# FFN weight casts in the modulation stage instead of the first projection stage

## The edit

`phase_mod` gets the 32 steps: three float32 and three bfloat16 buffers, the load of step s+1 issued ahead of the `ada_w` block of step s, and the cast and store of step s behind it. The casts rotate over GpSimd, VectorE, GpSimd and ScalarE. Steps 24 to 31 have no `ada_w` block. `phaseA0` loses its steps and their buffers.

```diff
         mod = sbt(K, ph, [128, 48, 2], F32)
         abT = sbt(K, ph, [128, 48], F32)
         nw = sbt(K, ph, [128, 8], F32)
-        for l in range(2):
+        fins = sbrot(K, ph, 3, [128, FH], F32)
+        fouts = sbrot(K, ph, 3, [128, FH], BF16)
+        engs = Rot(["pool", "dve", "pool", "act"])
+        wcl = [(l, m, nm, kc) for l in range(2) for m, nm in ((0, "ffn_wg"), (1, "ffn_wu")) for kc in range(KC)]
+        wst = {}
+
+        def w_load(i):
+            l, m, nm, kc = wcl[i]
+            a = fins.next()
+            S.D("sp", a.t[:, :], K.inp[nm][l][kc * 128:(kc + 1) * 128, :], [], [a.r])
+            wst[i] = a
+
+        def w_cast_store(i):
+            l, m, nm, kc = wcl[i]
+            a = wst.pop(i)
+            b = fouts.next()
+            e = engs.next()
+            if e == "act":
+                S.I("act", "copy", [a.r], [b.r], out=b.t[:, :], in_=a.t[:, :])
+            else:
+                S.I(e, "tensor_copy", [a.r], [b.r], out=b.t[:, :], in_=a.t[:, :])
+            S.D("sp", K.WGb[l][m][kc * 128:(kc + 1) * 128, :], b.t[:, :], [b.r], [K.R_WG[l][m][kc]])
+
+        def m_block(i):
+            l, cb = divmod(i, 12)
             awv = K.inp["ada_w"][l].rearrange("(kc p) n -> p kc n", p=128)
-            for cb in range(12):
-                aw = awts.next()
-                S.D("sp", aw.t[:, :, :], awv[:, :, cb * 512:(cb + 1) * 512], [], [aw.r])
-                ps, rps = bank(K)
-                for kc in range(KC):
-                    S.I("pe", "matmul", [aw.r, csil.r], [rps], ps[0:2, 0:512], lhsT=csil.t[:, kc, :], rhs=aw.t[:, kc, :], start=(kc == 0), stop=(kc == KC - 1))
-                if cb % 2:
-                    S.I("act", "copy", [rps], [modrow.r], out=modrow.t[0:2, cb * 512:(cb + 1) * 512], in_=ps[0:2, 0:512])
-                else:
-                    S.I("dve", "tensor_copy", [rps], [modrow.r], out=modrow.t[0:2, cb * 512:(cb + 1) * 512], in_=ps[0:2, 0:512])
+            aw = awts.next()
+            S.D("sp", aw.t[:, :, :], awv[:, :, cb * 512:(cb + 1) * 512], [], [aw.r])
+            ps, rps = bank(K)
+            for kc in range(KC):
+                S.I("pe", "matmul", [aw.r, csil.r], [rps], ps[0:2, 0:512], lhsT=csil.t[:, kc, :], rhs=aw.t[:, kc, :], start=(kc == 0), stop=(kc == KC - 1))
+            if cb % 2:
+                S.I("act", "copy", [rps], [modrow.r], out=modrow.t[0:2, cb * 512:(cb + 1) * 512], in_=ps[0:2, 0:512])
+            else:
+                S.I("dve", "tensor_copy", [rps], [modrow.r], out=modrow.t[0:2, cb * 512:(cb + 1) * 512], in_=ps[0:2, 0:512])
+            if cb == 11:
+                m_final(l)
+
+        def m_final(l):
             mp, rmp = bank(K)
             for j in range(48):
                 S.I("pe", "transpose", [modrow.r, K.ident.r], [rmp], out=mp[:, 2 * j:2 * j + 2], in_=modrow.t[0:2, j * 128:(j + 1) * 128], identity=K.ident.t[0:2, 0:2])
@@ -259,6 +286,14 @@
                         scalar=1.0, in1=nw.t[:, :], op0=ALU.add, op1=ALU.mult)
                     S.I("dve", "tensor_copy", [mod.r], [K.modr], out=M[b].t[:, :, j], in_=mod.t[:, off:off + 8, j])
                     S.I("dve", "tensor_copy", [mod.r], [K.modr], out=M[g].t[:, :, j], in_=mod.t[:, off + 16:off + 24, j])
+        NW = len(wcl)
+        w_load(0)
+        for step in range(NW):
+            if step + 1 < NW:
+                w_load(step + 1)
+            if step < 24:
+                m_block(step)
+            w_cast_store(step)
         S.flush()
 
 
@@ -319,19 +354,6 @@
         gts = sbrot(K, ph, 2, [128, 512], F32)
         xts = sbrot(K, ph, 2, [128, 8, 512], F32)
         xins = sbrot(K, ph, 3, [128, 1024], F32)
-        fins = sbrot(K, ph, 2, [128, FH], F32)
-        fouts = sbrot(K, ph, 2, [128, FH], BF16)
-        wcl = [(l, m, nm, kc) for l in range(2) for m, nm in ((0, "ffn_wg"), (1, "ffn_wu")) for kc in range(KC)]
-
-        def wcast_step():
-            if not wcl:
-                return
-            l, m, nm, kc = wcl.pop(0)
-            a, b = fins.next(), fouts.next()
-            S.D("sp", a.t[:, :], K.inp[nm][l][kc * 128:(kc + 1) * 128, :], [], [a.r])
-            S.I("pool", "tensor_copy", [a.r], [b.r], out=b.t[:, :], in_=a.t[:, :])
-            S.D("sp", K.WGb[l][m][kc * 128:(kc + 1) * 128, :], b.t[:, :], [b.r], [K.R_WG[l][m][kc]])
-
         sqs = sbrot(K, ph, 2, [128, 8, 512], BF16)
         rstds = sbrot(K, ph, 2, [128, 512], F32)
         tmps = sbrot(K, ph, 2, [128, 512], F32)
@@ -370,8 +392,6 @@
             S.D("sp", K.XT[:, :, t0:t0 + n], xt.t[:, :, :n], [xt.r], blkres(K.R_XT, t0, n))
             norm_mod(K, S, xt, n, M["Am"], M["Bm"], j, hT, tmps, sq, rstd)
             yield
-            for _ in range(4):
-                wcast_step()
             qo, ko, ao = qos.next(), kos.next(), aos.next()
             for ci in list(range(4)) + list(range(8, 16)):
                 ps, rps = bank(K)
@@ -425,7 +445,6 @@
                 pend.pop(0)()
             S.D("sp", K.MIX[:, 0:4, t0:t0 + n], ao.t[:, :, :n], [ao.r], blkres(K.R_MIXa, t0, n))
         gens = [tile(t) for t in range(9)]
-
         next(gens[0])
         for t in range(9):
             next(gens[t])
@@ -433,8 +452,6 @@
                 next(gens[t + 1])
             for _ in gens[t]:
                 pass
-        while wcl:
-            wcast_step()
         S.flush()
```

## The program it belongs to

```python
# x (8, 4096, 1024), ctx (8, 256, 1024), c (8, 1024); all inputs float32
# ada_w (2, 1024, 6144), ffn_w_gate and ffn_w_up (2, 1024, 2816)
silu_c, silu_cc = jax.nn.silu(c), jax.nn.silu(c_ctx)
for i in range(2):
    mod = (silu_c @ ada_w[i] + ada_b[i])[:, None, :]
    mod_c = (silu_cc @ ada_w[i] + ada_b[i])[None, None, :]
    sh_m, sc_m, g_m, sh_f, sc_f, g_f = jnp.split(mod, 6, axis=-1)
    h = modulate(rmsnorm(x, norm_mix_w[i]), sh_m, sc_m)
    ...   # mixer of the layer: y
    x = x + g_m * y
    h = modulate(rmsnorm(x, norm_ffn_w[i]), sh_f, sc_f)
    x = x + g_f * ((jax.nn.silu(h @ ffn_w_gate[i]) * (h @ ffn_w_up[i])) @ ffn_w_down[i])
    ...   # the same for ctx, in layer 0 only
return rmsnorm(x, final_norm_w)
```

## The kernel as it stood

| | before |
|---|---|
| time, median of 3 (lowest to highest) | 6056.9 us (6051.48 to 6061.73) |
| the profiled execution, its time | 6060.02 us |
| its span, slowest core (all cores) | 6058.5 us (6014.1 to 6058.5) |
| TensorE, matmul busy over the span | 4099.2 us (68%) |
| DMA over the span | 628.15 MB, mean 104 GB/s |
| GpSimd casts of the FFN weights | 32, mean 2534 ns |
| TensorE waits for x, 190 to 1340 us | 247.1 us, 16 times (and 32.0 us once for ctx) |
| SyncE queue waits for GpSimd, 190 to 1340 us | 356.0 us, 32 times |
| load of `ffn_wg`, issue to landing | 1408 KB, median 7.8 us |
| load of `ada_w`, issue to landing | 2048 KB, median 10.7 us |

### Its profile

One profiled execution on the slowest core, in us unless ns is written; L12 is line 12 of the kernel. 1 busy time (PEld: TensorE's weight loads), 2 busy tenths in 40 slices (PEclk: granted clock), 3 DMA queues, 4 the chain that ended last, 5 costly groups with the idle time before them and its releaser, 6 DMA issues. The chain is left out here.

```text
span 6058.5 us, 66747 instructions; the slowest of 8 cores (6014.1 to 6058.5 us)
## 1 busy us (share of the span) xinstructions
PE 4099.2 (68%) x21180; PEld 1983.7 (33%) x21180; DVE 1622.6 (27%) x3374; ACT 1572.7 (26%) x2587; POOL 236.0 (4%) x259
## 2 busy tenths in 40 slices
PE   8545344477738888888846664444457488888897
PEld 1122222255513333333523322212222133333443
DVE  0112121266612222222212222763314122222222
ACT  0134243466511111111112222331113122222211
POOL 0000101000010000000001111110000100000000
PEclk9777677655569999999978886555566699999998
DMA  8643434310063333333442223221120633333332
GB/s 253 186 153 120 162 117 152 121 43 34 19 142 112 112 113 114 113 113 101 127 93 88 91 91 108 56 67 51 36 81 1 173 104 104 104 104 105 111 91 77
DMA packets 691353, 628.15 MB, mean 104 GB/s; under 512 B 106242, under 2 KB 591620, under 8 KB 683204
## 3 DMA queue, kind: packets, MB, share of 16 engines
q1 hardware_dynamic: 676980, 593.96, 32.4%
q0 software_dynamic: 14032, 29.92, 3.0%
HBM read 514.93 MB, written 138.78 MB: 108 GB/s over the span
## 5 line engine op out<-in xcount | busy, mean ns | idle before, releaser
L83 PE MATMUL pb<-t 128*128 128x512 bf16 (+10 forms) x21180 | 4099.2, 357 | 1939.4 <-DVE t L83 691.9
L83 PEld LDWEIGHTS pb<-t 128*128 128x128 bf16 (+5 forms) x21180 | 1983.7, 111 | 4054.6 <-issue 2642.3
L83 ACT ACTIVATE t<-pb 128x512 f32<-128x512 f32 (+5 forms) x1144 | 539.6, 485 | 1892.6 <-PE pb L83 1679.3
L83 ACT ACTIVATE t<-t 128x512 bf16<-128x512 f32 (+5 forms) x873 | 653.4, 748 | 852.1 <-DVE t L83 685.9
L83 DVE TENSOR_TENSOR t<-t,pb 128x512 bf16<-128x512 f32 (+1 forms) x374 | 251.5, 673 | 1082.1 <-PE pb L83 1013.7
L83 DVE SCALAR_TENSOR_TENSOR t<-pb,t 128x512 f32<-128x512 f32 (+2 forms) x368 | 282.0, 774 | 966.3 <-PE pb L83 734.3
L83 DVE TENSOR_TENSOR t<-pb,t 128x128 bf16<-128x128 f32 (+4 forms) x646 | 339.2, 543 | 469.9 <-PE pb L83 197.1
L83 DVE TENSOR_TENSOR t<-t 128x512 f32<-128x512 f32 (+3 forms) x446 | 257.6, 596 | 546.4 <-ACT t L83 542.2
L83 ACT ACT_TABLE_LOAD x141 | 180.9, 1283 | 833.0 <-PE pb L83 574.0
L83 ACT CAST t<-pb 128x256 bf16<-128x256 f32 (+1 forms) x267 | 126.5, 477 | 342.7 <-PE pb L83 204.1
L83 DVE SCALAR_TENSOR_TENSOR t<-t,pb 128x128 f32<-128x128 f32 (+1 forms) x528 | 183.1, 347 | 85.8 <-PE pb L83 31.8
(11 more groups left out here) (20 smaller groups left out, 63.2 us busy)
## 6 DMA issues: line engine op xcount, KB each, us to landing
t<-WG SPq DMA_DIRECT2D x374, 512.0 KB, 4.9
t<-ada_w SPq DMA_DIRECT2D x24, 2048.0 KB, 10.7
t<-XT SPq DMA_DIRECT2D x24, 2048.0 KB, 8.6
XT<-t SPq DMA_DIRECT2D x16, 2048.0 KB, 7.6
t<-ffn_wg SPq DMA_DIRECT2D x16, 1408.0 KB, 7.8
WG<-t SPq DMA_DIRECT2D x32, 704.0 KB, 3.7
t<-ffn_wu SPq DMA_DIRECT2D x16, 1408.0 KB, 7.4
t<-x SPq DMA_DIRECT2D x32, 512.0 KB, 6.8
```

The lines of the kernel that those rows point to most:

```text
L83: self.streams[eng].append((lambda e: getattr(e, meth)(*a, **kw), waits, eng, 1))
```

## Forecast, written ahead of the run

Modulation was taken as TensorE-bound with DMA nearly full, projection as bound by SyncE queue order. 6057 us plus 205 in modulation minus 180 in projection gave about 6080; predicted 6078 us, range 6040 to 6112, slower by over 0.2% at 0.6.

## Timing with the edit

The edit cost 1.5% of the run time.

The changed kernel takes 1.0154 times the time of the kernel before, 95% interval 1.0108 to 1.02: it is slower. Its quickest executions took 6133.43 and 6134.92 us, the quickest of before 6051.48 us. The profiled execution took 6137.92 us.

The account below looks back on a forecast made before the run.

Parts of the forecast that it names:

- What bounds the stages: Modulation is bound by TensorE with loads near DMA capacity (share 0.98); the projection stage by SyncE queue order.
- The saving: Projection stage: x loads follow sooner, gap 31.5 to about 9 us; seven tiles give 24 us each, the first about 10.
- The floor of modulation: Modulation stage: 119.5 MB of loads and stores at 307 GB/s take 389 us, where it ended at about 213.
- The casts stay hidden: Modulation stage: the moved weight casts, 2.5 us each on engines with little to do, add no time.
- Dry stretches at the ends of the layers: Modulation stage: the norm weights' refill holds the SyncE queue, so DMA runs dry for some 13 us, twice.
- The sum: Whole kernel: 6057 us before, plus 205 in modulation, minus 180 in projection, gives about 6080 us.
- bytes, start and drain: Modulation stage: 389 us for moving 119.5 MB, plus 6 us for start and drain.

## Afterwards

### Why the prediction was right or wrong

Forecast was 6078 us and slower; measured is slower, by 1.54% (1.08 to 2.0%), which is about 6150 us and outside the range of 6040 to 6112. The kernel is slower because the modulation stage grew by 281 us, from 215.08 to 496.46, while the projection stage gave back only 197. That growth is larger than the 205 us of the forecast mainly because stores of weights waited in the SyncE queue for casts on busy engines.

**What bounds the stages: right.** The prediction said that modulation has little DMA capacity to spare and that the projection stage loses its time to x loads that stand behind weight rounds in the SyncE queue. With the weight rounds left in the projection stage but put behind the x loads, one at a time and each loaded one round ahead, that stage fell from 961.8 to 794.9 us.

**The saving: right, slightly low.** Forecast were 180 us, measured 197. TensorE's gap before the transposes of a steady tile fell from 31.48 to 8.70 us (about 9 was said). The tile period fell from 107.5 us (645.50 - 538.05) to 81.9 us (751.31 - 669.39), 25.5 us each where 24 was said.

**The floor of modulation: right.** The forecast took the stage's 119.5 MB at 307 GB/s, 389 us. With all casts on GpSimd and a buffer for every small load, the stage took 384.13 us at 312 GB/s.

**"The casts stay hidden": the step that failed.** The prediction put 2.5 us of a cast against engines with little to do and asked no further. A cast's own 2.5 us are the small part of what it costs; its place on the engine is the large one. While `ada_w` blocks run, half of them stand on VectorE or ScalarE, behind the copy of an `ada_w` product out of PSUM. A store in the SyncE queue waits for the cast, so at every fourth step, the one whose cast is on ScalarE, the queue waits for the block that it gave out last. DMA then moves nothing for 12 us (63 to 75 us of the trace: share 0.00), and the next block reaches TensorE after 17.99 us instead of about 4. With all casts on GpSimd and nothing else changed, the stage ended at 428.80 us in place of 496.46. This is the main cause of the miss: 68 us, of which 48 went when the casts of ScalarE were on VectorE instead, behind a copy that is one block older, and 19 more with these on GpSimd too.

**Dry stretches at the ends of the layers: right in kind, their cost too small.** The second load of norm weights waits in the SyncE queue for the one buffer that both use. Forecast were 13 us twice. With all casts on GpSimd, DMA was indeed empty for 13 us at the end of each layer, but buffers of their own for the norm weights and the bias made the stage 44.7 us shorter. The stretch costs more than its empty time: TensorE's wait for the first block of the second layer was 21.45 us with the refill and 3.27 us without.

**The sum.** 197 us were saved, where 180 had been forecast, and 281 added, where it was 205. Of the 281, 68 are the casts behind copies, 45 the refills, taken away in this order, and 169 are what stays without either (384 - 215). So the casts are 68 of the 76 us by which the modulation stage was forecast too short. The refills are 19 more, and the rest took 11 less than the 395 us given to bytes, start and drain. The DMA shares say the same: 0.77 of 496 us leaves DMA empty for 114 us, 0.96 of 384 us for 15. The outcome in one sentence: the change moves 69 MB from a stage in which DMA was less than half busy into one where it was 0.75 on the mean and 0.98 while the blocks streamed, and then lets that stage's DMA stand idle for waits in its queue. With both waits taken out the kernel took 0.9993 of the time before (0.9965 to 1.002). With all casts on GpSimd but the refills left in, as the kernel before has them, it took 1.0061 (1.0007 to 1.0115): moving the weights gained nothing even so.

### What to carry to other kernels

A transfer that waits on its issuing queue holds up every transfer behind it, so follow each wait through the engine it ends on: what stands ahead of the awaited instruction there, and does that hang on the transfer given out last? If so, the prefetch is gone at that step, here in spite of three buffers for each kind of load. Before moving work out of a stage, look whether only its place in the queue hurts: the weight rounds cost 197 us where they stood, and 30 us behind the x loads and loaded one round ahead, without leaving the stage. That kernel took 5881 us, in one execution, against 6039 us at the quickest for the kernel before.

### What was not expected of the hardware

TensorE's granted clock in modulation was 1.00 where its blocks followed each other without a pause (30 to 60 us before the change). In the changed kernel TensorE paused some 2 to 9 us before most blocks and 18 to 23 us before every fourth; over stretches of 50 us between 50 and 450 us the clock was 0.66 to 0.83 of full speed, and the 16 float32 matmuls of a block mostly took 8.4 to 10 us instead of 7.03. In the dry stretch from 63 to 75 us the queue waits for such matmuls, 9.64 us long, so 2.6 us of it are the lower clock. A mean of 0.7 lies between the two levels, 1.2 and 2.4 GHz: part of the time at each.

The cast of 128 x 2816 float32 to bfloat16 took 2.53 us on GpSimd, 2.53 us on ScalarE and 1.60 us on VectorE. GpSimd, which was chosen for only half of the casts, was no slower than ScalarE, and it alone had no copies ahead of its casts.
